# Triangular inversion of a gated DeltaNet with four 32x32 matmul tiles in place of two 64x64 tiles

**Profiler page.** The page is one execution under the profiler, slowest core; times in us unless marked ns, Lnnn a source line. Parts: engine busy times, 40 slices in busy tenths (PEclk is TensorE's granted clock), DMA queues, the critical chain, the costliest instruction groups (busy, mean ns, idle before and its releaser), DMA issues.

```text
span 3091.2 us, 68823 instructions
## 1 busy us (share of the span) xinstructions
PE 2945.8 (95%) x28868; PEld 2492.8 (81%) x28868; DVE 1123.9 (36%) x2372; ACT 1120.3 (36%) x1961; POOL 1128.1 (36%) x663
## 2 busy tenths in 40 slices
PE   7999989989989999999999999999999899999998
PEld 6888878658868888888888887776588788888887
DVE  4222341744373335222232224237344732442210
ACT  4333232544333234333243323325523432343422
POOL 3334430434223343444433443314242233433444
PEclk9999997999999999999999999979999999999999
DMA  4333340101122232333333333301001322323233
GB/s 162 128 131 97 102 154 17 56 14 37 68 90 101 85 127 83 98 104 93 105 114 123 126 99 99 142 30 49 21 29 69 116 83 89 127 86 98 95 103 117
DMA packets 83997, 283.36 MB, mean 92 GB/s; under 512 B 13378, under 2 KB 22466, under 8 KB 81346
## 3 DMA queue, kind: packets, MB, share of 16 engines
q1 hardware_dynamic: 82066, 273.21, 27.1%
q10 hardware_dynamic: 1712, 6.94, 0.6%
HBM read 265.01 MB, written 15.09 MB: 91 GB/s over the span
## 4 chain that ended last, share of the span: by engine, by line
issue 55%; POOL 22%; PE 17%; DVE 2%; ACT 2%; POOLq 1%; DMA 0%; DVEq 0%; ACTq 0%; SPq 0%
POOL w_lo L2247 22%; PE pair L2298 5%; PE pair L410 2%; PE pair L421 1%; PE pair L447 1%; PE pair L300 1%; PE pair L396 1%; PE pair L1080 1%; DVE arena L1451 1%; PE pair L356 1%; PE pair L1082 1%; DVE arena L1548 0%; PE pair L332 0%; PE pair L1070 0%; ACT arena L1286 0%
## 5 line engine op out<-in xcount | busy, mean ns | idle before, releaser
L2247 POOL TENSOR_TENSOR w_lo<-raw,w_hi 128x1024 f16<-128x1024 f32 x451 | 992.5, 2211 | 1704.2 <-ACT w_hi L2243 1686.6
L2271 PE MATMUL pair<-h_hi,w_hi 128*128 128x260 f16 x4064 | 1116.2, 275 | 3.3 <-ACT mixed L485 1.9
L2271 PE MATMUL pair<-h_lo,w_hi 128*128 128x260 f16 x4064 | 1115.5, 274 | 0.0
L2271 PE MATMUL pair<-h_hi,w_lo 128*128 128x260 f16 x4064 | 1115.4, 274 | 0.0
L2271 PE MATMUL pair<-arena,w_hi 128*128 128x260 f16 x4096 | 689.7, 275 | 8.4 <-DVE arena L2872 8.4
L2243 ACT ACTIVATE w_hi<-raw 128x1024 f16<-128x1024 f32 x452 | 463.9, 1051 | 350.1 <-PE pair L2271 208.8
L2271 PE MATMUL pair<-arena,w_lo 128*128 128x260 f16 x2048 | 563.6, 275 | 0.0
L2271 PEld LDWEIGHTS pair<-h_hi,w_hi 128*128 128x128 f16 x4064 | 398.6, 98 | 80.1 <-issue 25.4
L2271 PEld LDWEIGHTS pair<-arena,w_hi 128*128 128x128 f16 x4096 | 402.1, 98 | 64.3 <-DVE arena L2872 9.5
L2271 PEld LDWEIGHTS pair<-h_hi,w_lo 128*128 128x128 f16 x4064 | 398.2, 98 | 54.1
L2271 PEld LDWEIGHTS pair<-h_lo,w_hi 128*128 128x128 f16 x4064 | 398.3, 98 | 53.2
(11 more groups left out here) (446 smaller groups left out, 3173.4 us busy)
## 6 DMA issues: line engine op xcount, KB each, us to landing
raw<-in_w_up SPq DMA_DIRECT2D x180, 512.0 KB, 3.5
raw<-in_w_z SPq DMA_DIRECT2D x84, 512.0 KB, 3.5
raw<-in_w_dn SPq DMA_DIRECT2D x64, 512.0 KB, 3.6
raw<-in_w_mg SPq DMA_DIRECT2D x48, 512.0 KB, 3.6
raw<-in_w_dn SPq DMA_DIRECT2D x32, 384.0 KB, 3.2
raw<-in_w_wb SPq DMA_DIRECT2D x24, 512.0 KB, 3.5
raw<-in_w_out SPq DMA_DIRECT2D x16, 512.0 KB, 3.4
arena<-in_slc_pages SPq DMA_DIRECT2D x32, 128.0 KB, 3.2
```

Source lines behind the costliest of these rows:

```text
L2247: e.tensor_tensor(w_lo[s % 4], raw[s % 2], w_hi[s % 4], ALU.subtract).then_inc(w_split, 1)
L2271: mm = pe.matmul(out, w[s % 4][:, kw, :], xx(kx), start=(first and i == 0 and p == 0), stop=(last and i == len(ks) - 1 and p == 2))
```

**Old kernel.**

| | before |
|---|---|
| median of 3 runs, us | 3089.06 (3080.03 to 3092.0) |
| profiled execution, us | 3092.99 |
| its span, us | 3091.2 |
| TensorE matmul busy, us (share of the span) | 2945.8 (95%) |
| TensorE weight load busy, us | 2492.8 (81%) |
| VectorE / ScalarE / GpSimd busy, us | 1123.9 / 1120.3 / 1128.1 |
| mean granted TensorE clock | 0.976 |
| recorded matmul passes | 28868 |

**Reference program.**

```python
def step(S, inp):
    qc, kc, vc, gc, bc = inp
    gcum = jnp.cumsum(gc, axis=-1)
    decay = masked_exp(gcum[..., :, None] - gcum[..., None, :], incl)
    L = jnp.where(strict, bc[..., :, None] * jnp.einsum('bhid,bhjd->bhij', kc, kc) * decay, 0.0)
    Tinv = lax.linalg.triangular_solve(eye + L, jnp.broadcast_to(eye, L.shape), left_side=True, lower=True, unit_diagonal=True)
    u = Tinv @ (vc * bc[..., None])
    w = Tinv @ (kc * (bc * jnp.exp(gcum))[..., None])
    v_new = u - w @ S
    ...
```

**Change tried.** In the first matmuls (step 0) and in the y and ty matmuls of steps 1 to 4, each head uses four 32x32 tiles on the diagonal instead of two 64x64 tiles. A tile takes 32 rows, and of the stationary operand the 32 columns in which its block lies; the moving operand keeps its 64 columns. Step 5 and the join keep 64x64 tiles. All other engines have the same instructions as before.

```diff
+    def diagonal(i):
+
+        if i > 4:
+            return [(o, slice(0, 64)) for o in halves_of_rows()]
+        return [(slice(32 * b, 32 * b + 32), slice(32 * (b % 2), 32 * (b % 2) + 32)) for b in range(4)]
+
...
                 for h in range(4):
-                    for o in halves_of_rows():
-                        mm = pe.matmul(y_of(t)[o, h, :], ls[t][o, h, :], idc[o, :], start=True, stop=True)
+                    for r, c in diagonal(0):
+                        mm = pe.matmul(y_of(t)[r, h, :], ls[t][r, h, c], idc[r, :], start=True, stop=True)
...
                 for h in range(4):
-                    for o in halves_of_rows():
-                        mm = pe.matmul(y_of(t)[o, h, :], ls[t][o, h, :], tab[t][o, 0, h, :], start=True, stop=True)
+                    for r, c in diagonal(i):
+                        mm = pe.matmul(y_of(t)[r, h, :], ls[t][r, h, c], tab[t][r, 0, h, :], start=True, stop=True)
...
                 for h in range(4):
-                    for o in halves_of_rows():
-                        pe.matmul(update_of(t)[o, 0, h, :], tab[t][o, 1, h, :], yb[t % 2][o, h, :], start=True, stop=True)
-                    for o in halves_of_rows():
-                        mm = pe.matmul(update_of(t)[o, 1, h, :], yb[t % 2][o, h, :], tab[t][o, 1, h, :],
+                    for r, c in diagonal(i):
+                        pe.matmul(update_of(t)[r, 0, h, :], tab[t][r, 1, h, c], yb[t % 2][r, h, :], start=True, stop=True)
+                    for r, c in diagonal(i):
+                        mm = pe.matmul(update_of(t)[r, 1, h, :], yb[t % 2][r, h, c], tab[t][r, 1, h, :],
                                        start=True, stop=True)
```

**Predicted.** TensorE was taken to bound the stretch where the change acts, so matmul gains or losses come out nearly whole. 416 sets summed to -3.8 to +3.8 us, fetch left unsized, giving no change: 3091 us, range 3079 to 3110.

**Outcome.** The edit hardly moved the run time (+0.36%).

| | before | after |
|---|---|---|
| median of 16 runs, us | 3091.64 (3077.52 to 3094.98) | 3100.74 (3089.35 to 3110.42) |
| ratio to before | | 1.0036 (95% interval 1.0025 to 1.0047) |
| profiled execution, us (its span) | 3092.99 (3091.2) | 3089.35 (3087.5) |
| mean granted TensorE clock in it | 0.976 | 0.978 |

What follows compares the result with a forecast made beforehand.

Steps and rivals of the forecast that it cites:

- Four tiles overlap: Steps 0 to 4 of the inversion: eight passes of a one-head set take 108 to 126 ns in place of 117.
- The rival that four tiles overlap only two at a time: Diagonal tiles in one bank: 234 ns a set, 49 us more, 3138 us; slower by over 0.5% got 0.15.
- 416 sets: 2 layers x 4 chunks x 4 heads x (1 + 4 levels x 3) sets; their sum is -3.8 to +3.8 us.
- 1,664 more passes to fetch may cost a little: Extra TensorE passes from the smaller tiles in the inversion; a possible small cost, given no size.
- the call of no change: Whole kernel: 3091 us, range 3079 to 3110; chance 0.79 of staying within 0.5%.

**Why the prediction was right in its call and range and wrong in its sum.**

- **The main cause of the measured outcome.** After the change TensorE runs out of instructions while it inverts. In the two stretches of the inversion (one per layer, from step 0 to the last join, 147.10 us in all before) it stands still in 12 new places, 8.7 us in all, in the middle of matmul groups. No semaphore releases it there. Every stop ends 1.2 to 1.6 us after a 16 KB packet on the instruction queue has landed, and within a layer the stops are whole multiples of 256 TensorE records apart. Two of them stand in step 5, whose 64x64 tiles did not change. When the same tiles and passes were spread out with long useless matmuls between the groups, the stops vanished, and the change became a gain of 2.75 us in the two stretches. When the streams of the tiles in steps 2 to 4 were halved, the stops grew to 13.0 us. What sets the moment at which a packet starts, no run shows.
- **Four tiles overlap, so that a set of one head takes 108 to 126 ns in place of 117: right.** The eight passes of a set took 111 ns, in one PSUM bank. The rival that four tiles overlap only two at a time, 234 ns a set and 3138 us in all, did not come about.
- **416 sets make -3.8 to +3.8 us: right for the matmuls.** With the stops out of the way they gave 2.75 us back, near the 416 x 6 ns = 2.5 us that the sets promise.
- **"1,664 more passes to fetch may cost a little": this is the term that was mis-sized.** The prediction gave it no number, and it cost 8.7 us of idle, 11.1 us with the run-out described under the sum, four times what the matmuls gain. The extra passes are not dear in number: with 64x64 tiles cut into halves of 32 columns the same number of passes brought no stop, as they went at 29 ns each. At 14 ns each, with a weight load for every pass, the densest 256 TensorE records of the stretches take 1.78 us; before they took 5.21 us, and 3.70 us with the halved 64x64 tiles. Two stopped blocks of 256 followed each other at 3.9 to 4.1 us. The trace of the kernel before could have shown the risk. Here are two rows of its waits (total us, times, longest us) and one of its timeline:

```profile
PE pair L2298 <- issue: 3.2, 2, 2.2
PE pair L1776 <- issue: 4.1, 5, 2.2
```

```profile
892.36 0.70 PE L1776 MATMUL pair<-arena 128*32 128x32 f32 x56 [2.24 <-issue]
```

L1776 is the line of narrow tiles from which the prediction read 9.0 ns a pass. It stops there after 8 of 64 passes. These seven stops, 7.3 us in all, are of the same kind: each ends 1.2 to 1.6 us after an instruction packet has landed, and within a layer they are whole multiples of 256 records apart.
- **The sum.** The inversion's stretches grew by 7.61 us, from 147.10 to 154.71. Their idle time grew by 8.08 us: 8.7 us of new stops, and 0.6 us less in all other waits. Their busy time fell by 0.47 us and not by 2.75, because a stop takes more than its recorded idle. The last pass before it, 0.21 us long in the records, runs out alone where the next one would have started some 14 ns behind it, and this counts as busy: 12 x 0.2 = 2.4 us. So 8.7 + 2.4 - 0.6 - 2.75 = 7.75 us, within 0.2 us of the growth.
- **The whole time.** 3100.74 against 3091.64 us, ratio 1.0036 (1.0025 to 1.0047), lies within half a per cent and inside 3079 to 3110, so the call of no change held, but on the slow side of it: the kernel did become slower. That the call held is in part luck. Half a per cent is 15.5 us, wide enough for a cost that the sum left out. The interval is 7.7 to 14.5 us; the stretches' 7.61 us come from one execution of each kernel and fall just short of it. In the two profiled executions, what lies outside the stretches was 11.3 us shorter after the change; it runs the same instructions. At mean clocks of 0.978 and 0.976, 67.9 against 74.2 us of full clock were missing over the span, so up to some 6.3 us of that is the clock of these two executions. Some 4 us more are shorter waits of TensorE: one for VectorE (13.5 in place of 15.5 us), the stops in the later lines named above (6.0 in place of 7.3) and idle without a releaser in one more line (7.0 in place of 7.7). The rest is open.
- **What the Trainium skill says.** The Trainium skill's page "Runtime: NRT & Kernel Launch", section "Instruction fetch mechanics", says that instruction memory is refilled in blocks of 16 KiB, 256 instructions; the trace agrees, with stops at multiples of 256 records. It also says: "The cost of crossing a 16 KiB boundary is one DMA tail-bump, mostly hidden." Here it was not hidden in 12 places, at up to 1.2 us each. The skill's page "TensorEngine Tiling (Array Packing)", section "Restrictions and Gotchas", has it that different row tiles cannot access one PSUM bank at the same time; 14 ns a pass for four row tiles in one bank, against 61 ns for a lone 64x64 tile (the join's eight passes in 0.65 us, less a last pass of 0.22), says otherwise for tiles that write different partitions.

**What to carry to other kernels.**

Before splitting matmuls into smaller tiles that run side by side, count instructions per microsecond as well as array time: two records (weight load and matmul) for each pass, over the densest few microseconds. If the split halves the time per instruction, look in a trace of the kernel for idle time with no releaser that recurs at multiples of a fixed number of instructions and follows a packet on the instruction queue. Look before the change too: other narrow tiles of the kernel may show it already, as they did here. In this kernel the narrow tiles paid, by 2.75 us, only once long matmuls stood between the groups. Whether fewer instructions for the same product would do it as well, no run tried.

**What the runs showed of the hardware that was not expected.**

- A pass of a 64x64 tile with 32 moving columns kept the pace of one with 64 columns: 29 ns each, two tiles side by side. With 32x32 tiles the same cut brought eight passes from 111 to some 60 ns. So the stream did not set the pace of the 64x64 tiles at 32 columns. The weight columns may; no run varied them alone.
- In both kernels with streams of 32 columns, the mean granted clock over the inversion's stretches was lower than before (0.90 and 0.90 with 64x64 tiles; 0.82 and 0.93 with 32x32 tiles; 0.98 before). These are means over spells at 2.4 and at 1.2 GHz. With long useless matmuls between the groups it was 1.00, that is 2.4 GHz throughout. The kernel with the halved 64x64 tiles had no new stops, so the stops alone do not explain the fall.
